# Other start addresses and chunk pitches in SBUF for the matmul operands that are kept as a high and a low half

**Profile.** One profiled execution on the slowest core, in us unless ns is written; L12 is line 12 of the kernel. 1 busy time (PEld: TensorE's weight loads), 2 busy tenths in 40 slices (PEclk: granted clock), 3 DMA queues, 4 the chain that ended last, 5 costly groups with the idle time before them and its releaser, 6 DMA issues.

```text
span 1964.0 us, 42323 instructions
## 1 busy us (share of the span) xinstructions
PE 1946.0 (99%) x16150; PEld 1904.9 (97%) x16150; DVE 1429.2 (73%) x2593; ACT 1019.4 (52%) x1525; POOL 152.7 (8%) x192
## 2 busy tenths in 40 slices
PE   9999999999999999999999999999999999999998
PEld 9999989999999999899999999999999999989998
DVE  6774787887688768879878875667765775667763
ACT  4443687554455446865546444565445444465443
POOL 0001123000100011320010000000000000100000
PEclk9999999999999999999999999999999999999999
DMA  7454433445454544245553665435564555435554
GB/s 262 171 198 166 164 108 123 179 171 190 153 186 171 185 167 155 108 150 193 194 192 129 226 235 196 151 131 192 192 219 176 193 200 207 150 129 186 195 216 153
DMA packets 46831, 346.66 MB, mean 177 GB/s; under 512 B 5345, under 2 KB 6417, under 8 KB 9233
## 3 DMA queue, kind: packets, MB, share of 16 engines
q1 hardware_dynamic: 44416, 335.63, 47.5%
q0 software_dynamic: 2320, 9.74, 1.5%
HBM read 344.29 MB, written 1.07 MB: 176 GB/s over the span
## 4 chain that ended last, share of the span: by engine, by line
PE 81%; issue 9%; DVE 5%; ACT 2%; DVEq 1%; POOLq 0%; POOL 0%; DMA 0%; ACTq 0%; SPq 0%
PE ps L591 26%; PE ps L592 26%; PE ps L593 26%; DVE w_lo L1911 1%; POOLq L2797 0%; ACT w_hi L1237 0%; DVE pj L2359 0%; DVE cst L2380 0%; DVE pj L2356 0%; ACT scratch L1588 0%; DVE scratch L2325 0%; PE ps L927 0%; DMA raw<-in_w_up 0%; DVEq L2358 0%; PE ps L938 0%
## 5 line engine op out<-in xcount | busy, mean ns | idle before, releaser
L1911 DVE TENSOR_TENSOR w_lo<-raw,w_hi 128x1024 fp32r<-128x1024 f32 (+1 forms) x582 | 748.8, 1313 | 167.3 <-ACT w_hi L1237 165.3
L1237 ACT ACTIVATE w_hi<-raw 128x1024 fp32r<-128x1024 f32 (+1 forms) x582 | 635.2, 1122 | 122.8 <-PE ps L593 105.3
L591 PE MATMUL ps<-x_hi,w_lo 128*128 128x256 f32 (+3 forms) x2416 | 686.0, 284 | 3.1 <-DVE x_lo L1998 1.4
L592 PE MATMUL ps<-x_lo,w_hi 128*128 128x256 f32 (+3 forms) x2416 | 676.5, 280 | 0.0
L593 PE MATMUL ps<-x_hi,w_hi 128*128 128x256 f32 (+3 forms) x2416 | 676.2, 280 | 0.0
L591 PEld LDWEIGHTS ps<-x_hi,w_lo 128*128 128x128 f32 x2416 | 453.9, 188 | 11.8 <-issue 7.0
L592 PEld LDWEIGHTS ps<-x_lo,w_hi 128*128 128x128 f32 x2416 | 454.6, 188 | 0.8
L593 PEld LDWEIGHTS ps<-x_hi,w_hi 128*128 128x128 f32 x2416 | 454.7, 188 | 0.0
L591 PE MATMUL ps<-hid_hi,w_lo 128*128 128x256 f32 (+1 forms) x1536 | 431.8, 281 | 0.8 <-DVE hid_lo L2109 0.5
L592 PE MATMUL ps<-hid_lo,w_hi 128*128 128x256 f32 (+1 forms) x1536 | 431.3, 281 | 0.0
L593 PE MATMUL ps<-hid_hi,w_hi 128*128 128x256 f32 (+1 forms) x1536 | 430.3, 280 | 0.0
(11 more groups left out here) (330 smaller groups left out, 1555.5 us busy)
## 6 DMA issues: line engine op xcount, KB each, us to landing
raw<-in_w_up SPq DMA_DIRECT2D x176, 1024.0 KB, 4.8
raw<-in_w_down SPq DMA_DIRECT2D x64, 1408.0 KB, 6.0
raw<-in_w_in SPq DMA_DIRECT2D x36, 1024.0 KB, 4.8
raw<-in_w_out SPq DMA_DIRECT2D x16, 1024.0 KB, 4.8
cst<-row_copy POOLq DMA_DIRECT2D x2, 1088.0 KB, 8.7
raw<-in_w_up SPq DMA_DIRECT2D x4, 512.0 KB, 6.7
cst<-in_consts POOLq DMA_DIRECT2D x1, 1537.5 KB, 6.8
prm<-in_prm POOLq DMA_DIRECT2D x2, 690.0 KB, 7.6
```

The lines of the kernel that those rows point to most:

```text
L591: mm(dst, w_lo[:, j, cols], xa, start=first, stop=False)
L592: mm(dst, w_hi[:, j, cols], xb, start=False, stop=False)
L1237: fn(w_hi[:, j, c], raw[:, j, c], ACT.Copy).then_inc(hi_done, 1)
L1911: v.tensor_tensor(w_lo[:, j, c], raw[:, j, c], w_hi[:, j, c].bitcast(F32), ALU.subtract)\
```

**Old kernel.**

- time, median of 3 runs: 1965.76 us (1965.74 to 1966.13)
- the profiled execution: its own time, its span: 1965.76 us, 1964.0 us
- TensorE (PE) busy: 1946.0 us, 99%, 16150 matmuls
- its weight loads (PEld) busy: 1904.9 us, 97%
- VectorE, ScalarE, GpSimd busy: 1429.2, 1019.4, 152.7 us
- matmul records with x_hi, hid_hi or a plain half as moving operand, in each of the three lines L591 to L593: 2416 + 1536 + 1088
- of these with 272 or 274 columns, in each line: 704 plain, 528 hid, 672 x
- chain that ended last: PE 81%, issue 9%, VectorE 5%, ScalarE 2%

**Task.**

```python
def first_block(x, meta, ...):
    h = jnp.concatenate([meta, x], axis=1)
    for l in range(DEPTH):
        h = layer_norm(ALPHA * h + 0.5 * swiglu(h, ffn1_w_gate[l], ffn1_w_up[l], ffn1_w_down[l]), ln1_g[l], ln1_b[l])
        proj = h @ w_in[l]
        ...
        mix = jnp.concatenate([y_ssd, y_fox, y_mla], axis=-1) @ w_out[l]
        h = layer_norm(ALPHA * h + mix, ln2_g[l], ln2_b[l])
        h = layer_norm(ALPHA * h + 0.5 * swiglu(h, ffn2_w_gate[l], ffn2_w_up[l], ffn2_w_down[l]), ln3_g[l], ln3_b[l])
    return h[:, N_META:]

def second_block(x, ...):
    for l in range(DEPTH):
        x = x + 0.5 * swiglu_2(rmsnorm(x, ffn1_norm[l]), ffn1_w_gate[l], ffn1_w_up[l], ffn1_w_down[l])
        p = rmsnorm(x, mix_norm[l]) @ w_in[l]
        ...
        x = x + jnp.concatenate([y_pool, y_four, y_attn], axis=-1) @ w_out[l]
        x = x + 0.5 * swiglu_2(rmsnorm(x, ffn2_norm[l]), ffn2_w_gate[l], ffn2_w_up[l], ffn2_w_down[l])
    return rmsnorm(x, final_norm)
```

**Modification.** The gaps between the halves become other sizes, the padding inside the `x` and `hid` buffers goes away, and so `x`, `plain` and `hid` get other start addresses. For T1 the low half of `x`, `plain` and `hid` moves by 32 elements or by -96 against the high half; the pitches of T1 stay. For T2 the place is now looked up by stage (three for each layer of the second stack): start offsets of the high and the low half, and a pitch. In stage 0 the pitch is 272 elements, in the others 256 as before. The stage variable is a Python value, set where the instructions of TensorE, ScalarE and VectorE are emitted. No instruction is added, removed or put in another order.

```diff
--- before.py
+++ after.py
@@ -203,20 +203,19 @@
             return Signal(sem(name), per_layer, start)
 
 
-        LINE = 16
         raw = sb("raw", [P, 2, 2 * W_WIDE])
         w_hi = sb("w_hi", [P, 2, 2 * W_WIDE], F32R)
-        sb("gap", [P, 2 * LINE])
+        sb("gap", [P, 32])
         w_lo = sb("w_lo", [P, 2, 2 * W_WIDE], F32R)
-        sb("gap0", [P, LINE])
-        x_hi_all = sb("x_hi", [P, KD * X_PITCH + 2 * LINE], F32R)
-        sb("gap1", [P, 2 * LINE])
+        sb("gap0", [P, 48])
+        x_hi_all = sb("x_hi", [P, KD * X_PITCH], F32R)
+        sb("gap1", [P, 96])
         x_lo_all = sb("x_lo", [P, KD * X_PITCH], F32R)
-        sb("gap2", [P, LINE])
+        sb("gap2", [P, 16])
         rstd = sb("rstd", [P, T1])
         h = sb("h", [P, KD, T1])
         pj = sb("pj", [P, IN1, T1])
-        PLAIN_HALF = KD * X_PITCH + 64
+        PLAIN_HALF = KD * X_PITCH + 96
         PLAIN_AT, PLAIN_W = 640, PLAIN_HALF + KD * X_PITCH
         assert 2 * T1 <= PLAIN_AT and PLAIN_AT + PLAIN_W <= IN1 * T1
         plain = nc.alloc_sbuf_tensor_at("plain", [P, PLAIN_W], F32R, offset=nc.sbuf_base - (IN1 * T1 - PLAIN_AT) * 4)
@@ -230,13 +229,14 @@
         neg_mean = sb("neg_mean", [P, T1])
         kept = sb("kept", [P, 2 * KD])
         small = sb("small", [P, 96])
-        HID_HI_W, HID_LO_W = NF * T1 + 4 * LINE, NF * T1 + 2 * LINE
-        HID_HI_T2, HID_LO_T2 = 3 * LINE, LINE
-        hid_hi_all = sb("hid_hi", [P, HID_HI_W], F32R)
-        hid_lo_all = sb("hid_lo", [P, HID_LO_W], F32R)
-
-        SCRATCH = HID_HI_W + HID_LO_W
-        hid_at = nc.sbuf_base - SCRATCH * 4
+        hid_hi_all = sb("hid_hi", [P, NF * T1], F32R)
+        hid_lo_all = sb("hid_lo", [P, NF * T1], F32R)
+
+        HID_BYTES = NF * T1 * 4
+        hid_at = nc.sbuf_base - 2 * HID_BYTES
+        SCRATCH = 2 * NF * T1
+        X_LAYOUT = ((0, 0, T1), (32, 0, T2), (0, 0, T2), (32, 32, T2), (48, 16, T2), (48, 48, T2))
+        HID_LAYOUT = ((0, 0, T1), (16, 16, T2), (48, 16, T2), (16, 32, T2))
         scr = nc.alloc_sbuf_tensor_at("scratch", [P, SCRATCH], F32, offset=hid_at)
         ps = ctx.enter_context(nc.psum_tensor("ps", [P, 8, 512], F32))
 
@@ -263,19 +263,24 @@
             return buffer[:, 0:n * pitch].rearrange("p (k t) -> p k t", k=n)
 
         x_hi, x_lo = chunks(x_hi_all, KD, X_PITCH), chunks(x_lo_all, KD, X_PITCH)
-        xt_hi, xt_lo = chunks(x_hi_all, KD, T2), chunks(x_lo_all, KD, T2)
-        hid_hi, hid_lo = chunks(hid_hi_all, NF, T1), chunks(hid_lo_all[:, 2 * LINE:], NF, T1)
-        hidt_hi, hidt_lo = chunks(hid_hi_all[:, HID_HI_T2:], NF, T2), chunks(hid_lo_all[:, HID_LO_T2:], NF, T2)
+        stage = [-1]
+        hid_hi, hid_lo = chunks(hid_hi_all, NF, T1), chunks(hid_lo_all, NF, T1)
 
         plain_hi, plain_lo = (chunks(plain[:, i * PLAIN_HALF:i * PLAIN_HALF + KD * X_PITCH], KD, X_PITCH) for i in range(2))
         squares = [pj[:, 0, :], pj[:, 1, :], std[:, 1, :], silu[:, 0, :], silu[:, 1, :], prod[:, 0, :], prod[:, 1, :],
                    std[:, 0, :]]
 
         def x_of(T):
-            return (xt_hi, xt_lo) if T == T2 else (x_hi, x_lo)
+            if T != T2:
+                return x_hi, x_lo
+            at_hi, at_lo, pitch = X_LAYOUT[stage[0]]
+            return chunks(x_hi_all[:, at_hi:], KD, pitch), chunks(x_lo_all[:, at_lo:], KD, pitch)
 
         def hid_of(T):
-            return (hidt_hi, hidt_lo) if T == T2 else (hid_hi, hid_lo)
+            if T != T2:
+                return hid_hi, hid_lo
+            at_hi, at_lo, pitch = HID_LAYOUT[stage[0] // 3 * 2 + (1 if stage[0] % 3 else 0)] if stage[0] >= 0 else (0, 0, T2)
+            return chunks(hid_hi_all[:, at_hi:], NF, pitch), chunks(hid_lo_all[:, at_lo:], NF, pitch)
...
-        used[0] = HID_HI_T2 + KD * T2
-        cat_hi2, cat_lo2 = hidt_hi[:, 0:KD, :], hidt_lo[:, 0:KD, :]
+        used[0] = KD * T2
+        cat_hi2 = hid_hi_all[:, 0:KD * T2].rearrange("p (k t) -> p k t", k=KD)
+        cat_lo2 = hid_lo_all[:, 0:KD * T2].rearrange("p (k t) -> p k t", k=KD)
         early = [scr[:, at + KD // 2 * T2 + 512 * i:at + KD // 2 * T2 + 512 * (i + 1)]
-                 for at in (HID_HI_T2, HID_HI_W + HID_LO_T2) for i in range(2)]
+                 for at in (0, NF * T1) for i in range(2)]
         fold = early[0].rearrange("p (e c t) -> p e c t", e=2, c=2)
         pq = early[1].rearrange("p (e d) -> p e d", e=4)
         cosine = early[2][:, 0:2 * HALF].rearrange("p (a s) -> p a s", a=2)
...
@@ -1195,6 +1201,7 @@
             pe.wait_ge(ones_set, 1)
             for n in range(CLOCK_STEPS):
                 mm(ps[:, 7, 0:T2], rstd[:, 0:P], rstd[:, 0:T2], start=True, stop=True)
+            stage[0] = -1
             for l in range(DEPTH):
                 t0, q, r0 = l * TURNS1, l * 2, l * 3
                 T = OUT_T[l]
@@ -1212,6 +1219,7 @@
             for l in range(DEPTH):
                 t0, q, e0, r0 = l * TURNS2 + BLOCK2_TURN, l * 2 + 2 * DEPTH, l * 4 + EVENT2, l * 3 + 3 * DEPTH
 
+                stage[0] = 3 * l
                 if l == 0:
                     crossing_up(q, t0 + SEC2["ffn1"], e0, 3 * DEPTH - 1, T2)
                 else:
@@ -1219,7 +1227,9 @@
                 down(q, t0 + SEC2["ffn1"] + UP_T, r0, T2)
                 pe.wait_ge(prm_in, l * 16 + (16 * DEPTH + 16))
                 pe.wait_ge(consts_in, 16 * (1 + len(CONST_PARTS)))
+                stage[0] = 3 * l + 1
                 pieces = mixer2(l, t0 + SEC2["in"], e0 + 1, l * 3 + 1)
+                stage[0] = 3 * l + 2
                 out_proj(t0 + SEC2["out"], e0 + 2, r0 + 1, T2, (cat_hi2, cat_lo2), OUT2_BANK, pieces, CAT_ORDER)
                 up(q + 1, t0 + SEC2["ffn2"], e0 + 3, T2, {1: lambda: rms_mean_square(l * 3 + 2)})
                 down(q + 1, t0 + SEC2["ffn2"] + UP_T, r0 + 2, T2)
...
```

More of the change, by code:

```diff
@@ L464, in build @@
         atok = take(2, T2)
-        used[0] = HID_HI_W + HID_LO_T2 + KD * T2
+        used[0] = NF * T1 + KD * T2
         vtok = take(2, 512)
@@ L469, in build @@
         poolm = take(2, T2)
-        y_squares = scr[:, HID_HI_T2 + 14 * T2:HID_HI_T2 + 22 * T2].rearrange("p (k t) -> p k t", k=KD)
+        y_squares = scr[:, 14 * T2:22 * T2].rearrange("p (k t) -> p k t", k=KD)
         def plain_par(name, k=0, n=1):
@@ L1889, in _ @@
                 if l < DEPTH - 1:
+                    stage[0] = 3 * l + 3
                     down(t0 + SEC2["ffn2"] + UP_T, r0 + 2, True, s0 + 2, T2, "nextg")
```

**After the run.** Change in run time: +1.3%.

The changed kernel takes 1990.20 us (median of 4 runs, 1990.04 to 1991.24) against 1965.75 us (1965.35 to 1966.13): the ratio is 1.0126, 95% interval 1.0108 to 1.0143. It is 24.5 us slower.

What follows compares the result with a forecast made beforehand. The prediction took the pace of TensorE's matmuls as the bound, PE being always busy. From 1965.8 us it took 7 us off for the first stack and 1 us for the second: 1958 us, 1934 to 1973 in 8 cases of 10.

Steps and rivals of the forecast that it cites:

- The bound: Whole kernel: the pace of TensorE's matmuls sets the time, other engines and transfers have slack; the change acts only through pace.
- what the second stack could gain or lose: Second stack, 256 columns: other starts add at most 5 us (7,488 matmuls x 0.7 ns); 1 us gain taken, net of pitch 272.
- The way to the other side: Second stack: new places or pitch 272 lose 9.5 us in one FFN of four, ending at 1975 us; slower had 0.22.
- The gain of the first stack: First stack, 5,712 matmuls of 272 or 274 columns: 120 instead of 126 ns would give 34 us; about a fifth expected, 7 us.
- The distance of 140 ns: Down projection at T1: distances of 120, 140, then 120 ns, so part of the loss seems to depend on addresses.
- The forecast's own reason for caution: First stack: pitches stay, so much of the move only shifts which chunk meets which address; hence about a fifth, 7 us.

**Why the prediction was wrong.**

The change gives new SBUF starts, and in one stage another pitch (the step from chunk to chunk), to the operands of TensorE's matmuls, each held as a high and a low half. The forecast was 1958 us, 1934 to 1973, faster than before; the kernel went from 1965.75 to 1990.20 us.

**The bound was right.** The forecast said that only the pace of the matmuls sets the time and that the change can act through nothing else. After the change every count is the same, the other engines are as busy as before, and PE is busy for 1974.2 instead of 1946.0 us.

**The main cause.** In the second stack, where the operand has 256 columns, the kernel before had both halves 64 bytes past a multiple of 256 bytes, with the weight halves at 128 and 0 modulo 256 and a pitch of 1024 bytes; a matmul started every 113.3 ns. The change moved most stages off that place, and a matmul there starts every 117.8 to 119.1 ns. With the second stack's starts and pitch alone put back the changed kernel takes 1963.4 us, so this layout costs about 27 us: 26.8 by the two times, 28.0 when the slowed stretches are added up in the traces.

**It is the distance to the weights, not the address.** In the kernel before with weights and operands moved together by 64 bytes the time was 1965.7 us; with only the weights moved by 64 bytes, 2002.9 us. Of the sixteen pairs of places modulo 256 bytes, in steps of 64, only two paced at 113 ns, both halves at 64 or both at 192 bytes; the other fourteen took 117.7 to 120.0. The loss does not come from ScalarE, VectorE or GpSimd working meanwhile: in the last down projection of the changed kernel the pace is 117.8 ns where all three are idle, too.

**The step that failed first: what the second stack could gain or lose.** The forecast took two windows of the kernel before, 112.4 and 113.1 ns, as a good and a less good place, so that other starts were worth 5 us at most, and it booked a gain of 1 us. But by the distances between starts both stages pace at 113.3 ns. The shorter window read lower because it counts about two matmuls under way at its start: 30 us / 267 is 112.4, 30 us / 265 is 113.2. So there was no such difference to win, and instead of a gain of 1 us the new layout of the second stack lost about 27 us. All stages stood at one place, 64 bytes past a multiple of 256 in both halves, and it was one of the two fast ones; the even pace alone did not tell that. From there the changed starts could only lose.

**The way to the other side had the right mechanism and too small a reach.** It said that the second stack already has its good places and that new ones, or the pitch of 272, bring back a loss of 6 ns in one FFN of four: 9.5 us. The loss for each matmul was smaller, 4.1 to 5.1 ns, but all four FFNs were hit: only the down projection of one FFN and one input projection, which kept the old place, kept the pace. The pitch does cost by itself: with good starts and only x's pitch at 272 elements in one up projection that stage went to 117.3 ns (3.2 us more), and with 288 in another to 118.0 ns (4.5 us more).

**The gain of the first stack was over-sized.** The forecast took a distance of 120 ns seen in a timeline at 272 columns as within reach for all and booked a fifth of it, 7 us. With the second stack's layout put back, all the rest of the change gave 2.3 us: 125.5 to 125.0 ns for the hidden layer, 127.7 to 127.2 for the operand with 274 columns. In the changed kernel's own trace the first stack reached its last down projection only 1.0 us earlier than before. The distance of 140 ns beside it, which the forecast read as a loss to be won back, was a rare one: 494 to 496 of 527 distances in each such down projection already lay between 119 and 131 ns. The forecast's own reason for caution, that unchanged pitches mostly shift which chunk meets which address, fits the small gain. The stage that alternated between two fast places at a pitch of 288 and was still slow points to the pitch, which the first stack keeps, as the cause of its slower pace. Whether a pitch of a multiple of 256 bytes would bring its wider matmuls nearer to their columns' time was not tried.

**What stays open.** The runs show which places are slow, not the circuit behind it. That the reads of weights and of the moving operand meet in memory fits the time of 2002.9 us with the weights alone moved, but no run looks into it, and the transfers that go on meanwhile (DMA share 0.48 in the last down projection of the changed kernel) were not set apart. Why both halves have to lie at the same place, and why an odd multiple of 64 bytes is good and 0 and 128 are not, is not shown either.

**What to carry to other kernels.**

Where PE is busy throughout and its pace is above the columns' time, the places of the moving operand and of the weights against each other, modulo 256 bytes, are worth a look: here, at 256 columns, a bad place cost 4 to 6% of every matmul's pace. Compare paces by distances between starts and not by short windows' counts, and measure one stage for each candidate place: one run gave ten of them. Do not take an even pace of all stages for room to gain: here they all stood at one of the two fast places, and fourteen of the sixteen are slower.

**What the runs showed that was not expected.**

- At 256 columns the fast pace, 113.33 ns, is 272 cycles of 2.4 GHz, to the cycle; fourteen of sixteen placements take 10 to 16 cycles more on average.
- A slow place is not slow in the same way everywhere. With both halves at 0 the distances of each chunk ran through 113 to 124 ns; at 3 and 0 (units of 64 bytes, high and low half) they were the same in every chunk, 118, 115 and 127 ns for its three products.
- With wider operands the same layout can run at two paces: `plain` with 258 columns paced at 121.0 to 121.1 ns in the changed kernel and where, with the T2 starts put back, the pitch of x was changed, and at 120.0 ns with the T2 starts put back and with ten other T2 starts, all with the same places of `plain` and of the weights. The first up projection, with 272 columns, paced at 125.5 to 125.6 ns in the changed kernel and with the ten other T2 starts, and at 124.5 ns in the two runs with the T2 starts put back, again from the same places. Each is worth about 1.1 us, and no run shows what decides it, so differences of 1 or 2 us between these kernels need care.
